# One encoder layer on eight cores: an item's root and norm ahead of another's low half, and the dense values' low halves in two parts

## What was changed

The sixth item of the order (the one summed at step 6) is rooted and normed at step KT - 2 = 6, right behind that step's gate slices and ahead of the low half of the item transposed there; before, this was done at the start of step 7. Value slice 0 (`S_VA`) is split behind that item's halves in place of ahead of them. The low halves of the dense values (eight DVE instructions) were made at step KT + 3, ahead of both dense key items; now four are made at step KT + 4 between the two dense key items, and four behind `va_end_sum`, in the section that follows. POOL's first split for the output projection waits for the tenth item's transpose (`item_t`) and no longer for `vb_lo`.

```diff
--- before.py
+++ after.py
@@ -471,7 +471,7 @@
                 return by_act(STEPS[step + 2])
             gates_7 = by_act(STEPS[KT - 1])
             if step < KT - 1:
-                return gates_7[:2] if step == KT - 3 else gates_7[2:] + [S_VA]
+                return gates_7[:2] if step == KT - 3 else gates_7[2:]
 
             return [S_VA + k for k in {KT - 1: (1,), KT: (2,), KT + 1: (3, 4), KT + 2: (5,), KT + 3: (6, 7)}.get(step, ())]
 
@@ -717,7 +717,7 @@
             gp.wait_ge(w_lo_pool, KT)
             gp.memset(VAT[HD:, LAST_M].bitcast(F32), 0.0).then_inc(va_zero, 1)
             gp.wait_ge(va_zero, 1)
-            gp.wait_ge(vb_lo, MT)
+            gp.wait_ge(item_t, N_ITEMS)
             for s in range(S_OUT, S_OUT + EARLY):
                 split_slice(s)
             for u in range(UNITS):
@@ -848,7 +848,7 @@
                                rawKB[:, :, :, :].rearrange("p m h d -> p (m h d)"), ACT.Square).then_inc(kb_sq, 1)
 
             for step in range(2 * KT):
-                if step < KT and item_sum_at(step - 1) is not None:
+                if step < KT and item_sum_at(step - 1) is not None and step != KT - 1:
                     item_rooted(item_sum_at(step - 1))
                 if step == 6:
                     act.wait_ge(stat_sum, 3)
@@ -866,8 +866,12 @@
                     item_squares(item_sum_at(step + 1))
                 for s in slices_of(step):
                     hi_slice(s)
+                if step == KT - 2:
+                    item_rooted(item_sum_at(step))
                 if item_at(step) is not None and step != KT - 1:
                     item_high(item_at(step))
+                if step == KT - 2:
+                    hi_slice(S_VA)
                 for m in SQUARES.get(step, ()):
                     square_rows(m)
                 for m in SQUARES.get(step, ()):
@@ -1108,8 +1112,8 @@
                     kv = ps[:, b, :].rearrange("p (t c) -> p t c", t=2)
                     dv.tensor_copy(rawV[:, 2 * b:2 * b + 2, :], kv[:, :, NKV * HD:]).then_inc(v_raw, 1)
 
-            def vb_low():
-                for m in range(MT):
+            def vb_low(tiles):
+                for m in tiles:
                     dv.wait_ge(vb_hi, m + 1)
                     src = rawV[:, m, :].rearrange("p (h d) -> p h d", d=HD)
                     dv.scalar_tensor_tensor(out=VB[:, m, :, HD:], in0=src, scalar=rstd[:, m:m + 1],
@@ -1158,14 +1162,18 @@
                     strip_sum(STRIP_STEPS[step])
                 if step == KT - 1:
                     item_sums(7)
-                if step == KT + 3:
-                    vb_low()
                 if step == 0:
                     row_stats(*STATS[step])
                     bias_table()
                     tables()
+                if step == KT - 2:
+                    item_normed(item_sum_at(step))
                 if item_at(step) is not None and step != KT - 1:
                     item_low(item_at(step))
+                if step == KT - 2:
+                    lo_slice(S_VA)
+                if step == KT + 4:
+                    vb_low(range(MT // 2))
                 if step in STATS and step:
                     row_stats(*STATS[step])
                 if step == KT:
@@ -1179,6 +1187,7 @@
                 if m == LAST_M:
                     dv.wait_ge(va_end_out, 1)
                     dv.tensor_tensor(va_end[:, :], ps[0:HD, m, :], va_end[:, :], ALU.add).then_inc(va_end_sum, 1)
+                    vb_low(range(MT // 2, MT))
                     rows, src = slice(0, HD), va_end[:, :]
                 dv.wait_ge(va_hi, i + 1)
                 dv.scalar_tensor_tensor(out=VAT[rows, m, :, HD:], in0=src.rearrange("p (h d) -> p h d", d=HD),
```

## What the kernel has to compute

```python
h = rms_norm(x, ln_g[i])
proj = h @ w_in[i]
qa, ka, va, ga, qb, kb, vb, gb = jnp.split(proj, list(SPLITS), axis=-1)
...
ya = mixture_of_dilations(qa, ka, va, rel_bias).reshape(B, S, D_A)      # 8 heads of 64
qb = apply_rope(rms_norm(qb.reshape(B, S, N_HEADS_B, HEAD_DIM), qn_b[i]), cos, sin) * scale
kb = apply_rope(rms_norm(kb.reshape(B, S, N_KV_B, HEAD_DIM), kn_b[i]), cos, sin)
yb = gqa_dense_blocks(qb, kb, vb)                                       # 8 heads on 2 key heads
y = jnp.concatenate([ya * jax.nn.silu(ga), yb * jax.nn.silu(gb)], axis=-1)
x = x + y @ w_out[i]
x = x + (p[i] @ w_ple[i]) * jax.nn.sigmoid(x @ w_pgate[i])
```

## Baseline

| quantity | before |
|---|---|
| time, median of 3 (range) | 196.04 us (196.04 to 196.26) |
| profiled execution: its own time | 196.12 us |
| profiled execution: span of the slowest core | 194.3 us (cores 193.0 to 194.3) |
| PE busy | 187.7 us, 97% |
| DVE busy | 151.0 us, 78% |
| ACT busy | 132.2 us, 68% |
| POOL busy | 69.5 us, 36% |
| granted PE clock, by core | 0.996 to 1.0 of full |
| PE's waits of the whole span that the trace names | 1.5 us (gates), 0.8 us (raw), 0.6 us (KTB), 0.2 us (small) |

### Its profile

One profiled execution on the slowest core, in us unless ns is written; L12 is line 12 of the kernel. 1 busy time (PEld: TensorE's weight loads), 2 busy tenths in 40 slices (PEclk: granted clock), 3 DMA queues, 4 the chain that ended last, 5 costly groups with the idle time before them and its releaser, 6 DMA issues.

```text
span 194.3 us, 3137 instructions; the slowest of 8 cores (193.0 to 194.3 us)
## 1 busy us (share of the span) xinstructions
PE 187.7 (97%) x1067; PEld 160.6 (83%) x1067; DVE 151.0 (78%) x271; ACT 132.2 (68%) x251; POOL 69.5 (36%) x98
## 2 busy tenths in 40 slices
PE   7999999999999999998999989999999999999992
PEld 3588888888999999976878868889999988878892
DVE  6368888811998899899899985898898965496941
ACT  5358766602978886797699745599888985753920
POOL 4000000043705520100000099999999997320000
PEclk9999999999999999999999999999999999999999
DMA  6999999999999989536111710169894823589111
GB/s 147 266 303 347 328 342 319 265 231 258 277 280 337 320 286 316 151 110 121 56 54 54 176 47 0 56 187 152 221 281 108 124 81 108 178 178 311 39 54 54
DMA packets 22527, 36.54 MB, mean 188 GB/s; under 512 B 2208, under 2 KB 9120, under 8 KB 22512
## 3 DMA queue, kind: packets, MB, share of 16 engines
q1 hardware_dynamic: 21360, 32.16, 59.5%
q10 hardware_dynamic: 1152, 4.19, 7.0%
HBM read 35.78 MB, written 0.57 MB: 187 GB/s over the span
## 4 chain that ended last, share of the span: by engine, by line
PE 67%; DVE 21%; ACT 4%; DMA 3%; issue 2%; SPq 1%; ACTq 0%
PE ps L1286 13%; PE ps L1284 13%; PE ps L1285 13%; PE ps L1459 5%; PE ps L1443 5%; DVE KTA L1086 4%; PE ps L1331 4%; PE ps L1346 4%; DVE w_low L977 3%; DMA U<-strip_scratch 3%; PE ps L1411 3%; PE ps L1412 3%; DVE KTB L1086 1%; ACT w_high L750 1%; ACT KTA L819 1%
## 5 line engine op out<-in xcount | busy, mean ns | idle before, releaser
L1284 PE MATMUL ps<-w_high,hT 128*128 128x512 f32 (+1 forms) x166 | 58.8, 354 | 0.0
L1286 PE MATMUL ps<-w_low,hT 128*128 128x512 f32 (+1 forms) x166 | 57.9, 349 | 0.0
L1285 PE MATMUL ps<-w_high,hT 128*128 128x512 f32 (+1 forms) x166 | 57.8, 348 | 0.0
L977 DVE TENSOR_TENSOR w_low<-w_loaded,w_high 128x512 fp32r<-128x512 f32 x57 | 36.8, 689 | 8.6 <-ACT w_high L750 8.5
L750 ACT ACTIVATE w_high<-w_loaded 128x512 fp32r<-128x512 f32 x57 | 33.2, 624 | 11.1 <-PE ps L1286 5.7
L1286 PEld LDWEIGHTS ps<-w_low,hT 128*128 128x128 f32 x166 | 31.4, 189 | 4.1
L1284 PEld LDWEIGHTS ps<-w_high,hT 128*128 128x128 f32 x166 | 31.4, 189 | 3.9
L1285 PEld LDWEIGHTS ps<-w_high,hT 128*128 128x128 f32 x166 | 31.4, 189 | 3.8
L677 POOL CAST w_high<-w_loaded 128x512 fp32r<-128x512 f32 (+1 forms) x17 | 8.8, 520 | 53.8 <-PE ps L1286 47.2
L1207 DVE TENSOR_TENSOR PT<-ps,PT 128x512 fp32r<-128x512 f32 (+1 forms) x32 | 18.4, 617 | 3.8 <-ACT PT L917 3.8
L678 POOL TENSOR_TENSOR w_low<-w_loaded,w_high 128x512 fp32r<-128x512 f32 (+1 forms) x17 | 20.7, 1218 | 1.4
(11 more groups left out here) (211 smaller groups left out, 381.1 us busy)
## 6 DMA issues: line engine op xcount, KB each, us to landing
w_loaded<-stream_d SPq DMA_DIRECT2D x48, 256.0 KB, 9.7
x_rows<-x_rows_d ACTq DMA_DIRECT2D x8, 512.0 KB, 7.1
hT_loaded<-stream_d SPq DMA_DIRECT2D x7, 512.0 KB, 11.8
w_loaded<-w_out_d SPq DMA_DIRECT2D x13, 256.0 KB, 3.1
w_loaded<-w_pgate_d SPq DMA_DIRECT2D x13, 256.0 KB, 3.9
U<-strip_scratch SPq DMA_DIRECT2D x8, 216.0 KB, 6.5
w_loaded<-stream_d SPq DMA_DIRECT2D x8, 128.0 KB, 10.9
U<-strip_scratch SPq DMA_DIRECT2D x8, 128.0 KB, 6.5
```

What stands on the lines that cost most here:

```text
L977: dv.tensor_tensor(low(s), loaded(s), high(s).bitcast(F32), ALU.subtract).then_inc(w_lo_dve, 1)
L1284: pe.matmul(dst, lhs[0], rhs[0], start=first, stop=False, skip_group_check=skip)
L1285: pe.matmul(dst, lhs[1], rhs[0], start=False, stop=False, skip_group_check=skip)
L1286: return pe.matmul(dst, lhs[0], rhs[1], start=False, stop=last, skip_group_check=skip)
```

## Measured

New time over old: 1.0232, so slower.

The changed kernel takes 200.56 us, the median of 9 executions, against 196.04 us before: a ratio of 1.0232 with a 95% interval of 1.0219 to 1.0245. It is 4.5 us slower, and the prediction was 0.7 us faster.

The account below looks back on a forecast made before the run. PE was taken to bound the kernel nearly everywhere; with nothing counted for the first wait and 0.7 us won at the second, 196.04 - 0.7 = 195.35 us, 8 in 10 between 194.9 and 196.05.

Parts of the forecast that it names:

- the norm put ahead: At PE's 0.84 us wait before the transposes at 88.42: norm done about 2 us sooner, transposes near 87.6, nothing counted.
- wait at 93 us, for value slice 1: Slice 1's low half still ends about 93.38, PE takes it at 93.44; PE waits there for what it wins at 88.
- four VB halves moved behind the dense keys: Before the first scores: KTB's low halves end 1.1 us sooner, scores start at 113.9 not 114.64, 0.7 us won.
- The step that failed: VB low halves on DVE: eight taken at 2.18 us, the four moved ones at 1.1 us.
- they cost little: Four moved VB halves (1.1 us) partly fill DVE's wait for ACT behind the last value tile; needed only by first value product.
- The way to slower that the prediction named: GpSimd begins 1.5 us earlier; DVE's VB and KTB work runs a quarter slower, 1.2 us, delaying first maxima: 196.5 us; slower 0.07.

## Review

### Why the prediction was wrong

The main cause of the measured outcome is that the change lets GpSimd split weight slices beside the dense values' low halves (VB) on VectorE: GpSimd begins 1.2 us earlier (behind 28.5 us of idle time in place of 29.7), and the first VB instruction comes at 110.46 us in place of 109.56. A VectorE instruction with two SBUF inputs and a GpSimd instruction that reads SBUF hold each other up. Eight VB instructions took 7.6 us in place of 2.2. With the same order and the same early start, but one input of each VB instruction from PSUM, they took 2.2 us and the kernel 195.67 us, a ratio of 0.9955 to the kernel before, where the changed kernel has 1.0232.

The Trainium skill, page "SBUF — State Buffer", section "Who interferes with whom", has the rule: a VectorE instruction with two SBUF inputs contends with a GpSimd instruction that reads SBUF, since its second input comes through the read interface that both share. It calls that an exclusive lock, in which the order of issue decides who waits. The traces agree: single VB instructions of 417 to 1461 ns beside GpSimd's of 0.6 and 1.3 us, 346 ns alone, and no delay with one input from PSUM. The low half of the last value tile took 1.84 us where GpSimd was splitting already; where it started 0.3 us ahead of GpSimd's subtraction it took 0.76 us, and the subtraction 1.61 in place of 1.29.

Point by point:

- That the norm put ahead would win nothing in the end was right, but not by the path that was named, and that is in part luck. The prediction let PE wait at 93 us, for value slice 1, for all that it won at 88. With this part alone PE had no wait at 93; its wait of 0.84 us at 88 gave way to one of 0.55 us right behind the transposes, for VectorE's copy of the dense values out of PSUM, which the prediction didn't have. The cores took 193.2 to 194.4 us, against 193.2 to 194.2.
- That four VB halves moved behind the dense keys would free the first scores, worth 0.7 us, was right as a mechanism and near in size: with the hold-up of VB taken away the kernel was 0.45% or 0.7 to 0.9 us faster, and PE had no wait at the scores.
- The step that failed took the VB durations of the kernel before, 2.18 us for eight, into the new place. They had been measured with GpSimd idle, 29.7 us of idle time ended by the last VB instruction. The change removes just this wait of GpSimd. The four VB halves between the dense key items took 3.77 us and not 1.1, so the first scores waited 2.26 us and not 0; the four behind the last value tile took 3.87 us, and where the prediction said that they cost little, the value tiles behind them came late and PE waited 2.02 us ahead of the second scores. With these four alone held up the kernel took 198.52 us, a ratio of 1.0109.
- The way to slower that the prediction named had the right engines, with the wrong mechanism, the wrong size and too small a chance. It had VB and KTB (4.99 us together, given as 4.9) a quarter slower, 1.2 us in all, with GpSimd 1.5 us earlier where 1.2 was measured. VB took 3.5 times as long (7.64 / 2.18), and KTB, whose first input is in PSUM, wasn't touched at all: 1.39 us for two instructions in both kernels. It isn't a slowdown by a share of bandwidth, it is one instruction waiting for the end of another: each VB instruction ended 0.14 or 0.15 us behind the end of a GpSimd instruction of twice to four times its length, so short instructions suffer most.
- The prediction had no term for PE's clock. On the two slowest cores it fell to 1.2 GHz behind the second wait, worth 1.7 us, and the slowest core sets the time. On five others it fell behind the first wait and cost nothing that shows, as PE then waited 0.4 or 0.5 us at the second scores in place of 2.0.

The early start alone, in the kernel before, was harmful too, but less: GpSimd caught three of the eight VB halves, VB took 4.00 us, and the cores took 194.6 to 197.9 us. That GpSimd shouldn't simply start later was shown as well: with its start put back behind the last VB half, and the rest of the change kept, VB was fast, but GpSimd started at 115.4 us and PE waited 3.5 us for its first addition of head outputs at 137 us; the cores took 197.1 to 199.1 us. The change had tied two things into one: with four VB halves moved back, the old wait would come too late for GpSimd, and without it GpSimd meets VB.

What stays open: why the clock fell behind the first wait on five cores, behind the second on two, and not at all on one, with a first wait of 2.3 us on all of them; and no run tried an order in which GpSimd's splits and the VB halves both fit.

### What to carry to other kernels

When a change removes a wait of GpSimd, list the VectorE instructions that will now run beside it and look at where their inputs lie: here those with two SBUF inputs each waited for a GpSimd instruction, and those with one in PSUM didn't. Durations from a profile hold only for the neighbours that they had there; a long idle time of an engine, ended by the very instructions that you are about to move, is a sign that it was kept apart from them. A small VectorE instruction beside a long GpSimd instruction can cost what the GpSimd instruction costs, so such encounters belong where VectorE has slack, or one of the inputs into PSUM. And when cores of one program differ, count from a common instruction on: the differences between the cores then turned out to be one event, the late fall of the clock.

### What the runs showed of the hardware

- The hold-up goes both ways: with VectorE's low half of the last value tile (1.84 us) behind GpSimd's subtraction, GpSimd's next cast took 1.07 us in place of 0.61; with that low half 0.2 or 0.3 us ahead, it took 0.74 or 0.76 us, and GpSimd's cast 1.02 us, or its subtraction 1.61 us in place of 1.29.
- One wait of PE can be enough for a fall of the clock to 1.2 GHz, and need not be. In the changed kernel's profiled execution it fell behind a wait of 2.26 us on five of eight cores. Of the other three, two lost it behind the next wait of 2.0 us, after 6 us of work, and one kept it. With the last VB group alone held up, a single wait of 1.96 us was followed by the fall on three cores (mean clock 0.991) and not on five (1.0).
- At 1.2 GHz matmuls of 512 columns started every 0.43 us, at 2.4 GHz every 0.23 us. The Trainium skill, page "TensorE: Matmul & The Clock Gate", section "Wait — 56ns, not 53.3ns?", gives 426.7 ns and 215.7 ns from start to start. The first agrees; for the second these runs show 0.227 to 0.23 us, and that is what counts here.
